# Decoder layer on eight cores: exponentials per PSUM bank over three banks, projection tiles on two banks, down weights issued later

## Chip, cores and metric

One Trainium2 chip (trn2), all eight cores. Each core computes two of the sixteen sequences by itself; no data passes between cores. The metric is the device time of the slowest core in microseconds. The profile is of one execution, on the slowest core.

## What is computed

One decoder layer on x of 16 sequences x 2048 positions x 1024 channels. Cut to its core:

```python
proj = x @ w_in                       # q, k, v of both mixers and the gates
# mixer A (8 heads of 64, 2 groups): three attentions, mixed by gates per head
o_cmp, probs = compressed_attention(q_nsa, k_cmp, v_cmp)      # 127 compressed blocks
idx = select_blocks(probs, S)                                 # top 8 of 32 blocks per position
o_slc = selected_attention(q_rot, k_s, v_s, idx)
o_win = window_attention(q_rot, k_w, v_w)                     # window of 512
y_a = gates[0] * o_cmp + gates[1] * o_slc + gates[2] * o_win
# mixer B: differential attention, causal, 4 heads of 2 x 64, values of 128
y_b = diff_attention(q_df, k_df, v_df, ...)
merged = gm[0] * (y_a @ w_branch_a) + gm[1] * (y_b @ w_branch_b)
h = layer_norm(ALPHA * x + merged @ w_o)
h = layer_norm(ALPHA * h + (silu(h @ w_gate) * (h @ w_up)) @ w_down)
```

## The kernel before

The program is written out by hand, engine by engine: `pe_program`, `act_program`, `dve_program`, `pool_program` and `sp_program` (TensorE, ScalarE, VectorE, GpSimd, SyncE) run the same stages for each of the core's two sequences, and semaphores order them. `tick(signal, point)` raises a semaphore when an instruction ends, `at(signal, point)` names what to wait for. An engine does its instructions in the order in which they are written. The stages are: x (load and transpose), np (projections of mixer A), na (sparse attention, with the projections of mixer B woven in), da (differential attention), mg (merge), wo (output projection and norm) and ff (feed-forward and norm).

PSUM has eight banks of 512 float32 columns; `pb(i)` is bank i. In the na stage `nsa_steps` makes a table of 248 steps for a sequence. A step is up to two banks of transposed scores of one head (`segs`, with the column `off` in the step's 1024), its `width` is 1024, 768 or 512 columns: 184 steps, 24 and 40. A step of compressed attention has one bank. `masked` steps are cut by GpSimd's `affine_select` before they are used. For step n the engines do:

- TensorE, `scores(n)` (L853 on): one to four matmuls (L863) into the pair of banks 0 and 1 or 2 and 3, by turns. It waits for the exponential of step n - 2 (signal `nexp`), and at a unit's start for `maskv`. At its last matmul it raises `nqk`.
- ScalarE, `act_na`: one ACTIVATE (L959) over the step's whole width, from both banks into the tile PT[n % 6], raises `nexp`.
- GpSimd, `pool_na`: the masks (L986, L990, L994), raises `nmask`.
- TensorE, `values(n)`, three steps later: matmuls of 65 or 97 columns (L883, L880) into banks 4, 5 and 6, which VectorE closes per head.

Into this are woven 56 projection tiles per sequence, `fill` (L914 on): tiles 0 to 15 are the values of mixer B (VD, L923), tiles 16 to 55 its queries and keys (L931). A tile is 8 matmuls of 512 columns, all into bank 7, cut into pieces: 2, 2, 2, 2 in the steps of tiles 0 to 15; 2, 1, 2, 1, 2 for tiles 16 to 23; from tile 24 on by turns 2, 2, 2, 2 and 3, 3, 2. The last piece of a tile stands behind `scores(n)`, the others behind `values(n - 3)`. After the exponential of the step with the last piece ScalarE copies the tile out (`dp_copy`: L1149 VD, L1156 draw, L1158 QD and KD), raising `dun_a`, and the first piece of the next tile waits for that. 32 steps of the 248 have no piece.

In the ff stage the hidden layer is done in two halves of 11 chunks. `pe_ff_tile` does a tile: 8 matmuls for the gate (L1593), 8 for the up part (L1598), 44 tiles to a half; then the down matmuls (L1624) run. GpSimd issues the weights: `ff_weights` one chunk `wgub` (L1575) into one of three buffers, when the chunk three back has been used; and eleven transfers of the half's down weights `WDN` (L1701), in `pool_ff` at jj == 2. In the first half the issue of chunks 0 to 2 comes earlier, in `pool_mg`.

## Time and profile before

| | us |
|---|---|
| median of 3 runs | 2706.57 (2704.85 to 2900.99) |
| the profiled execution | 2706.47 |
| its span, slowest core (core 2) | 2704.9 |
| spans of the eight cores | 2692.7 to 2704.9 |
| TensorE busy | 2412.9 (89%) |
| ScalarE busy | 1217.3 (45%) |
| VectorE busy | 1217.0 (45%) |
| GpSimd busy | 797.9 (29%) |

The span runs from the first to the last instruction; the time of an execution has a little around it. PE is TensorE, PEld its weight loads, ACT ScalarE, DVE VectorE, POOL GpSimd. The na stage of the first sequence lies at about 156 to 488 us, that of the second at about 1488 to 1820; the feed-forward stages begin near 910 and near 2240 us. The granted clock is 1.00 for full speed (2.4 GHz) and 0.50 for half (1.2 GHz). A busy share over a stretch says nothing of what an engine waits for: for that the idle time before a group, with what ended it, is to be read.

### The profile page before, as it was taken

The page shows a single profiled execution, that of the slowest core. Times are in us where ns is not written, and L with a number is a line of the kernel's source. Part 1 is how long each engine was busy: PE and PEld are TensorE (multiplying, and loading weights), DVE is VectorE, ACT ScalarE, POOL GpSimd, SP SyncE. Part 2 cuts the span into 40 slices and gives each one's busy share as a digit, 9 for nine tenths or more (in the row PEclk, how much of TensorE's full clock was granted, in tenths as well). Part 3 has the DMA queues.
Part 4 walks back from the last instruction along what each step waited for, and adds up shares of the span by engine and source line. Part 5 has one row for each costly group of instructions (what it writes and reads, how often), then busy time and mean ns, then how long its engine had stood idle before and what let it go on. Part 6 is the DMA issues. An engine that isn't in the chain of part 4 may idle for free.

```text
span 2704.9 us, 48562 instructions; the slowest of 8 cores (2692.7 to 2704.9 us)
## 1 busy us (share of the span) xinstructions
PE 2412.9 (89%) x16264; PEld 1236.6 (46%) x16544; DVE 1217.0 (45%) x2616; ACT 1217.3 (45%) x1578; POOL 797.9 (29%) x1427
## 2 busy tenths in 40 slices
PE   4978788888998899999979788888889988999998
PEld 2445455444444344444435454544444443444443
DVE  3755652344556412212675555524445662122237
ACT  2358768777414411011533686777772152100112
POOL 1133442333106500100641444424330163001018
PEclk9989999999999999999989898999999998999999
DMA  9520111601304532141673201116103216314302
GB/s 191 72 29 2 17 21 15 89 10 13 75 9 94 90 47 32 20 63 24 156 152 54 29 6 19 21 13 86 13 9 82 53 42 90 39 16 59 39 16 117
DMA packets 177470, 136.84 MB, mean 51 GB/s; under 512 B 89168, under 2 KB 162000, under 8 KB 176720
## 3 DMA queue, kind: packets, MB, share of 16 engines
q0 software_dynamic: 158736, 70.14, 22.2%
q1 hardware_dynamic: 18496, 63.59, 7.5%
q8 instruction: 142, 2.33, 0.4%
q14 instruction: 96, 0.79, 0.1%
HBM read 183.38 MB, written 16.78 MB: 74 GB/s over the span
## 4 chain that ended last, share of the span: by engine, by line
PE 71%; DVE 10%; ACT 8%; issue 7%; DMA 2%; POOL 1%; DVEq 0%; ACTq 0%; POOLq 0%; another core or an unknown queue 0%; SPq 0%
PE ps L1624 11%; PE ps L1593 11%; PE ps L1598 11%; PE ps L567 8%; PE ps L1189 4%; PE ps L863 4%; ACT PT L959 4%; PE ps L1203 3%; PE ps L931 3%; PE ps L1509 3%; PE ps L1173 2%; PE ps L1392 2%; PE ps L1384 2%; PE ps L883 2%; DMA xf<-x 1%
## 5 line engine op out<-in xcount | busy, mean ns | idle before, releaser
L959 ACT ACTIVATE PT<-ps 128x1024 bf16<-128x1024 f32 (+2 forms) x496 | 456.9, 937 | 159.7 <-PE ps L863 148.9
L1638 ACT ACTIVATE sgt<-ps 128x512 bf16<-128x512 f32 x176 | 105.1, 597 | 632.5 <-PE ps L1593 632.5
L1662 DVE TENSOR_TENSOR AT<-ps,sgt 128x512 bf16<-128x512 f32 x176 | 121.8, 692 | 510.8 <-PE ps L1598 480.2
L1593 PE MATMUL ps<-h1T,wgub 128*128 128x512 bf16 x1378 | 335.5, 384 | 12.9 <-DMA wgub<-wgu 11.3
L1598 PE MATMUL ps<-h1T,wgub 128*128 128x512 bf16 x1380 | 331.5, 380 | 1.5
L1252 ACT ACTIVATE DT<-ps 128x1024 bf16<-128x1024 f32 (+1 forms) x288 | 276.4, 979 | 100.5 <-PE ps L1173 99.0
L1624 PE MATMUL ps<-WDN,AT 128*128 128x512 bf16 x1377 | 304.7, 379 | 1.6
L990 POOL TENSOR_SCALAR_AFFINE_SELECT PT<-PT 128x128 bf16<-128x128 bf16 x512 | 147.8, 312 | 345.0 <-ACT PT L959 344.2
L1593 PEld LDWEIGHTS ps<-h1T,wgub 128*128 128x128 bf16 x1408 | 138.4, 99 | 178.8 <-issue 19.1
L1598 PEld LDWEIGHTS ps<-h1T,wgub 128*128 128x128 bf16 x1408 | 138.3, 98 | 168.1 <-issue 3.7
L931 PE MATMUL ps<-xT,dwbuf 128*128 128x512 bf16 x576 | 177.8, 385 | 37.9 <-ACT QD L1158 17.3
L1624 PEld LDWEIGHTS ps<-WDN,AT 128*128 128x128 bf16 x1408 | 137.2, 98 | 162.8
L1575 POOL DMA_DIRECT2D wgub<-wgu x44 | 38.5, 876 | 556.9 <-PE ps L1598 442.9
L883 PEld LDWEIGHTS ps<-VSW,PT 128*128 128x128 bf16 x3296 | 155.7, 99 | 89.2 <-issue 23.6
L1189 PE MATMUL ps<-VD,DT 128*128 128x129 bf16 x2176 | 180.9, 224 | 8.3 <-DVE ac L1318 5.2
L883 PE MATMUL ps<-VSW,PT 128*128 128x65 bf16 x3296 | 175.3, 196 | 11.9 <-POOL PT L990 6.2
L863 PE MATMUL ps<-Tq,KE 96*128 96x512 bf16 (+3 forms) x640 | 174.1, 353 | 5.2 <-ACT PT L959 4.1
L1189 PEld LDWEIGHTS ps<-VD,DT 128*128 128x128 bf16 x2176 | 135.2, 99 | 73.8 <-issue 51.8
L567 PE MATMUL ps<-xT,wbuf 128*128 128x512 bf16 x627 | 143.4, 387 | 22.2 <-SPq L560 11.0
L1203 PE MATMUL ps<-xT,mwbuf 128*128 128x512 bf16 x464 | 134.4, 386 | 12.3 <-ACT gth L1261 7.5
L1318 DVE COPY ac<-ps 128x387 f32<-128x387 f32 (+1 forms) x96 | 43.5, 510 | 179.4 <-PE ps L1189 178.3
L1509 PE MATMUL ps<-WO,MT 128*128 128x512 bf16 x500 | 117.9, 390 | 0.8 <-issue 0.2
(193 smaller groups left out, 3398.1 us busy)
## 6 DMA issues: line engine op xcount, KB each, us to landing
wgub<-wgu POOLq DMA_DIRECT2D x44, 512.0 KB, 5.6
xf<-x SPq DMA_DIRECT2D x32, 512.0 KB, 5.1
z2acc<-x SPq DMA_DIRECT2D x32, 512.0 KB, 7.4
out<-z2acc SPq DMA_DIRECT2D x32, 512.0 KB, 2.7
WDN<-wdn POOLq DMA_DIRECT2D x44, 256.0 KB, 10.7
mwbuf<-wgm POOLq DMA_DIRECT2D x32, 256.0 KB, 4.8
wbuf<-wn POOLq DMA_DIRECT2D x20, 256.0 KB, 7.9
dwbuf<-wd POOLq DMA_DIRECT2D x20, 256.0 KB, 4.3
```

What stands on the lines that cost most here:

```text
L567: mm = pe.matmul(pb(bank)[0:width, :], lhsT=w[:, k, :], rhs=xT[:, k, tg * 512:(tg + 1) * 512], start=k == 0, stop=k == 7)
L863: mm = pe.matmul(pb(b + off // 512)[:, off % 512:off % 512 + c1 - c0], lhsT=left, rhs=right, start=True, stop=True)
L883: mm = pe.matmul(pb(acc)[:, 65 * qb:65 * qb + 65], lhsT=p_, rhs=VSW[:, kb, v0 + g, 0:65], start=opens and c == c0, stop=closes and c + 128 ...
L931: mm = pe.matmul(pb(7), lhsT=dwbuf[i][:, k, :], rhs=xT[:, k, tg * 512:(tg + 1) * 512], start=k == 0, stop=k == 7)
L959: act.activation(out=PT[n % NPT][:, 0:st["width"]], in_=ps[:, b:b + 2, :].rearrange("p a b -> p (a b)")[:, 0:st["width"]], func=AF.Exp, sc ...
L1189: mm = pe.matmul(pb(4 + i // 3)[:, i % 3 * 129:i % 3 * 129 + 129], lhsT=DT[n % NDT][:, p0:p0 + 128], rhs=VD[:, kb, st["H"], 0:129], start= ...
L1203: mm = pe.matmul(pb(7), lhsT=mwbuf[t % 4][:, k, :], rhs=xT[:, k, tg * 512:(tg + 1) * 512], start=k == 0, stop=k == 7)
L1252: act.activation(out=DT[n % NDT][:].rearrange("p (c q) -> p c q", c=2)[:, :, 0:w], in_=ps[:, b:b + 2, 0:w], func=AF.Exp, scale=0.125).then ...
L1509: mm = pe.matmul(pb(b + hf), lhsT=MT[:, kc, tt * 128:(tt + 1) * 128], rhs=WO[:, kc, hf * 512:(hf + 1) * 512], start=kc == 0, stop=kc == 7)
L1593: mm = pe.matmul(pb(b), lhsT=wgub[j % 3][:, k, 0:128], rhs=h1T[:, k, cs], start=k == 0, stop=k == 7)
L1598: mm = pe.matmul(pb(b + 1), lhsT=wgub[j % 3][:, k, 128:256], rhs=h1T[:, k, cs], start=k == 0, stop=k == 7)
L1624: mm = pe.matmul(pb(b + hf), lhsT=AT[:, jj, tt * 128:(tt + 1) * 128], rhs=WDN[:, jj, hf * 512:(hf + 1) * 512], start=jj == 0, stop=jj == 10)
```

## The change

Four edits. The scores of the sparse attention go over banks 0, 1 and 2 in turn, bank by bank: `nsa_parts` gives each step its parts (bank and width), and a part waits for the exponential three parts back. Each part has its own exponential. Bank 3 is thereby free, and the projection tiles alternate between bank 3 (even) and bank 7 (odd), each waiting for the copy of the tile two back. The down weights are issued at jj == 5 in place of jj == 2. The masks and the values wait for a step's last part.

```diff
+def nsa_parts(steps):
+    out, q = [], 0
+    for st in steps:
+        out.append([((q + i) % 3, min(512, st["width"] - 512 * i)) for i in range(-(-st["width"] // 512))])
+        q += len(out[-1])
     return out
...
         def scores(n):
             st = steps[n]
-            b = 2 * (n % 2)
-            if n >= 2:
-                pe.wait_ge(*at("nexp", (s, n - 2)))
             if st["unit_starts"]:
                 pe.wait_ge(*at("maskv", st["unit"]))
             for kind, g, Q, hh, kb, c0, c1, off, mask, opens, closes in st["segs"]:
+                bank = parts[n][off // 512][0]
+                if off % 512 == 0:
+                    q = given.index((n, off // 512))
+                    if q >= 3:
+                        pe.wait_ge(*at("nexp", (s, *given[q - 3])))
...
-                mm = pe.matmul(pb(b + off // 512)[:, off % 512:off % 512 + c1 - c0], lhsT=left, rhs=right, start=True,
+                mm = pe.matmul(pb(bank)[:, off % 512:off % 512 + c1 - c0], lhsT=left, rhs=right, start=True,
                                stop=True)
-            mm.then_inc(*tick("nqk", (s, n)))
+                if off % 512 + c1 - c0 == parts[n][off // 512][1]:
+                    mm.then_inc(*tick("nqk", (s, n, off // 512)))
...
-            if k0 == 0 and m:
-                pe.wait_ge(*at("dun_a", (s, m - 1)))
+            if k0 == 0 and m > 1:
+                pe.wait_ge(*at("dun_a", (s, m - 2)))
...
-                    mm = pe.matmul(pb(7), lhsT=dwbuf[i][:, k, :], rhs=xT[:, k, tg * 512:(tg + 1) * 512], start=k == 0,
+                    mm = pe.matmul(pb(fill_bank(m)), lhsT=dwbuf[i][:, k, :], rhs=xT[:, k, tg * 512:(tg + 1) * 512], start=k == 0,
...
-            b = 2 * (n % 2)
-            act.wait_ge(*at("nqk", (s, n)))
-            if n >= NPT:
-                act.wait_ge(*at("npv", (s, n - NPT)))
-            act.activation(out=PT[n % NPT][:, 0:st["width"]],
-                           in_=ps[:, b:b + 2, :].rearrange("p a b -> p (a b)")[:, 0:st["width"]], func=AF.Exp,
-                           scale=0.125).then_inc(*tick("nexp", (s, n)))
+            for i, (bank, w) in enumerate(nsa_parts(steps)[n]):
+                act.wait_ge(*at("nqk", (s, n, i)))
+                if n >= NPT and i == 0:
+                    act.wait_ge(*at("npv", (s, n - NPT)))
+                act.activation(out=PT[n % NPT][:, 512 * i:512 * i + w], in_=pb(bank)[:, 0:w], func=AF.Exp,
+                               scale=0.125).then_inc(*tick("nexp", (s, n, i)))
...
-            pool.wait_ge(*at("nexp", (s, n)))
+            pool.wait_ge(*at("nexp", (s, n, len(nsa_parts(steps)[n]) - 1)))
...
+    def fill_bank(m):
+
+        return 7 if m % 2 else 3
...
-                if jj == 2:
+                if jj == 5:
                     if half:
                         pool.wait_ge(*at("dn", (s, 0, NTT - 1)))
```

On TensorE, around the start of a tile of KD in the first sequence's na stage (L863 scores, L931 projection piece, L883 values), before:

```order
1111 L931 MATMUL ps<-xT,dwbuf_148 128x512 x2
1112 L883 MATMUL ps<-VSW,PT_124 128x65 [waits s_nexp]
1113 L883 MATMUL ps<-VSW,PT_124 128x65 x7
1114 L863 MATMUL ps<-Tq_73,KW_77 128x256 [waits s_nexp]
1115 L863 MATMUL ps<-Tq_73,KW_77 128x256
1116 L863 MATMUL ps<-Tq_73,KW_77 128x384
1117 L863 MATMUL ps<-Tq_73,KW_77 128x128
1118 L883 MATMUL ps<-VSW,PT_125 128x65 [waits s_nmask]
1119 L883 MATMUL ps<-VSW,PT_125 128x65 x7
1120 L931 MATMUL ps<-xT,dwbuf_148 128x512 [waits s_dpa]
1121 L931 MATMUL ps<-xT,dwbuf_148 128x512 x2
```

And the same place now (L877 scores, L949 projection piece, L901 values):

```order
1056 L949 MATMUL ps<-xT,dwbuf_148 128x512 x2
1057 L901 MATMUL ps<-VSW,PT_124 128x65 [waits s_nexp]
1058 L901 MATMUL ps<-VSW,PT_124 128x65 x7
1059 L877 MATMUL ps<-Tq_73,KW_77 128x256 [waits s_nexp]
1060 L877 MATMUL ps<-Tq_73,KW_77 128x256
1061 L877 MATMUL ps<-Tq_73,KW_77 128x384 [waits s_nexp]
1062 L877 MATMUL ps<-Tq_73,KW_77 128x128
1063 L901 MATMUL ps<-VSW,PT_125 128x65 [waits s_nmask]
1064 L901 MATMUL ps<-VSW,PT_125 128x65 x7
1065 L949 MATMUL ps<-xT,dwbuf_148 128x512 [waits s_dpa]
1066 L949 MATMUL ps<-xT,dwbuf_148 128x512 x2
```

The order of the matmuls is the same. The second bank of the scores has a wait of its own for an exponential, and the wait `s_dpa` ahead of a tile now stands for the copy of two tiles ago.

On ScalarE, between two copies of the same stage, before:

```order
275 L1158 CAST QD<-ps 128x512 [waits s_dpp]
276 L959 ACTIVATE PT_124<-ps 128x1024 [waits s_nap]
277 L959 ACTIVATE PT_125<-ps 128x1024 [waits s_nap]
278 L959 ACTIVATE PT_126<-ps 128x768 [waits s_nap]
279 L959 ACTIVATE PT_127<-ps 128x1024 [waits s_nap]
280 L1158 CAST QD<-ps 128x512 [waits s_dpp]
```

Now:

```order
289 L1179 CAST QD<-ps 128x512 [waits s_dpp]
290 L977 ACTIVATE PT_124<-ps 128x512 [waits s_nap] x2
291 L977 ACTIVATE PT_125<-ps 128x512 [waits s_nap] x2
292 L977 ACTIVATE PT_126<-ps 128x512 [waits s_nap]
293 L977 ACTIVATE PT_126<-ps 128x256 [waits s_nap]
294 L977 ACTIVATE PT_127<-ps 128x512 [waits s_nap] x2
295 L1179 CAST QD<-ps 128x512 [waits s_dpp]
```

Four exponentials have become eight, and each has its own wait.

On GpSimd, from the last rows of the norm in wo to the first loads of the ff stage, before:

```order
423 L1476 TENSOR_TENSOR z2acc_197<-z2acc_197,lng_200 128x1024
424 L1701 DMA WDN_220<-wdn 128x2x512 x11
425 L1575 DMA wgub0_217<-wgu 128x8x256
426 L1575 DMA wgub1_218<-wgu 128x8x256
427 L1575 DMA wgub2_219<-wgu 128x8x256
428 L1575 DMA wgub0_217<-wgu 128x8x256
```

Now:

```order
423 L1497 TENSOR_TENSOR z2acc_197<-z2acc_197,lng_200 128x1024
424 L1596 DMA wgub0_217<-wgu 128x8x256
425 L1596 DMA wgub1_218<-wgu 128x8x256
426 L1596 DMA wgub2_219<-wgu 128x8x256
427 L1722 DMA WDN_220<-wdn 128x2x512 x11
428 L1596 DMA wgub0_217<-wgu 128x8x256
```

The eleven transfers of the down weights have moved behind the loads of chunks 3, 4 and 5; in the second half of the stage they move behind three more chunks in the same way.

## Rows read from the trace of the kernel before

**Rows 1.** Windows of na: us, busy of PE, PEld, DVE, ACT, POOL; clock, DMA.

```profile
156.00:325.00 169.00, 135.28 (x1411) 81.27 (x1435) 96.71 (x300) 126.37 (x155) 71.76 (x206) 0.94 0.17 19
325.00:492.00 167.00, 140.11 (x1437) 83.18 (x1462) 68.88 (x246) 124.25 (x152) 61.69 (x194) 0.97 0.14 17
```

**Rows 2.** Groups by line and form: busy us, mean ns | idle before, releasers.

```profile
L959 ACT ACTIVATE PT<-ps 128x1024 bf16<-128x1024 f32 x368 | 373.9, 1027 | 135.2 <-PE ps L863 127.2 <-PE ps L883 3.7 <-issue 0.3
...
L1593 PE MATMUL ps<-h1T,wgub 128*128 128x512 bf16 x1378 | 335.5, 384 | 12.9 <-DMA wgub<-wgu 11.3
...
L931 PE MATMUL ps<-xT,dwbuf 128*128 128x512 bf16 x576 | 177.8, 385 | 37.9 <-ACT QD L1158 17.3 <-ACT KD L1158 12.4 <-ACT draw L1156 4.9
...
L923 PE MATMUL ps<-wdv,xT 128*128 128x512 bf16 x230 | 72.5, 388 | 10.9 <-ACT VD L1149 8.4 <-DVE ybf L1086 0.7 <-issue 0.4
```

**Rows 3.** Waits over the whole span: us in total, times, longest.

```profile
PE ps L863 <- ACT PT L959: 9.7, 22, 1.9
```

**Rows 4.** Timeline of TensorE, na stage: start, us, work [idle before].

```profile
402.31 0.59 PE L931 MATMUL ps<-xT,dwbuf 128*128 128x512 bf16 x2 [0.41 <-ACT KD L1158]
...
404.67 0.60 PE L863 MATMUL ps<-Tq,KE 96*128 96x512 bf16 x2
405.10 0.60 PE L931 MATMUL ps<-xT,dwbuf 128*128 128x512 bf16 x2
405.54 0.40 PE L883 MATMUL ps<-VSW,PT 128*128 128x65 bf16 x8
405.78 0.59 PE L863 MATMUL ps<-Tq,KE 96*128 96x512 bf16 x2
...
407.28 0.59 PE L931 MATMUL ps<-xT,dwbuf 128*128 128x512 bf16 x2 [0.66 <-ACT QD L1158]
...
411.36 0.59 PE L931 MATMUL ps<-xT,dwbuf 128*128 128x512 bf16 x2 [0.55 <-ACT QD L1158]
...
439.94 0.38 PE L931 MATMUL ps<-xT,dwbuf 128*128 128x512 bf16 x1 [0.55 <-ACT KD L1158]
```

**Rows 5.** Timeline of ScalarE, the same stage.

```profile
326.08 0.60 ACT L959 ACTIVATE PT<-ps 128x512 bf16<-128x512 f32 x1 [0.21 <-PE ps L863]
326.58 0.58 ACT L1158 CAST QD<-ps 128x512 bf16<-128x512 f32 x1
...
405.42 1.02 ACT L959 ACTIVATE PT<-ps 128x1024 bf16<-128x1024 f32 x1 [0.42 <-PE ps L863]
406.34 0.58 ACT L1158 CAST QD<-ps 128x512 bf16<-128x512 f32 x1
406.80 1.04 ACT L959 ACTIVATE PT<-ps 128x1024 bf16<-128x1024 f32 x1
...
410.63 0.58 ACT L1158 CAST QD<-ps 128x512 bf16<-128x512 f32 x1
```

**Rows 6.** Timeline of GpSimd and TensorE at the start of ff, both sequences.

```profile
936.24 0.90 POOL L1575 DMA_DIRECT2D wgub<-wgu  x1 [7.82 <-PE ps L1598]
...
949.28 3.57 PE L1593 MATMUL ps<-h1T,wgub 128*128 128x512 bf16 x8 [6.69 <-DMA wgub<-wgu]
952.64 2.00 PE L1598 MATMUL ps<-h1T,wgub 128*128 128x512 bf16 x8
...
2274.73 3.57 PE L1593 MATMUL ps<-h1T,wgub 128*128 128x512 bf16 x8 [4.62 <-DMA wgub<-wgu]
...
2281.09 1.89 PE L1593 MATMUL ps<-h1T,wgub 128*128 128x512 bf16 x8
```

**Rows 7.** DMA issues: whole span; 935:944; 960:1070 (KB each, median us to landing).

```profile
WDN<-wdn POOLq DMA_DIRECT2D x44, 256.0 KB, 10.7
...
wgub<-wgu POOLq DMA_DIRECT2D x3, 512.0 KB, 12.1
...
wgub<-wgu POOLq DMA_DIRECT2D x8, 512.0 KB, 5.5
```

**Rows 8.** Window behind the second sequence's wait for wgub, columns as rows 1.

```profile
2274.70:2280.70 6.00, 5.97 (x15) 2.08 (x16) 0.00 (x0) 0.60 (x1) 0.00 (x0) 0.50 0.91 124
```

More of the change, by code:

```diff
@@ L293, in nsa_steps @@
             n, k = n + 1, k + piece
+    return out
+def nsa_parts(steps):
[3 more added lines that the diff above has]
+        q += len(out[-1])
     return out
@@ L847, in pe_na @@
         steps = nsa_steps(s)
+        parts = nsa_parts(steps)
+        given = [(n, i) for n in range(len(steps)) for i in range(len(parts[n]))]
         def scores(n):
             st = steps[n]
-            b = 2 * (n % 2)
-            if n >= 2:
-                pe.wait_ge(*at("nexp", (s, n - 2)))
             if st["unit_starts"]:
@@ L862, in scores @@
                     right = Tq[h][0:96, Q * 512 + c0:Q * 512 + c1]
-                mm = pe.matmul(pb(b + off // 512)[:, off % 512:off % 512 + c1 - c0], lhsT=left, rhs=right, start=True,
+                mm = pe.matmul(pb(bank)[:, off % 512:off % 512 + c1 - c0], lhsT=left, rhs=right, start=True,
                                stop=True)
-            mm.then_inc(*tick("nqk", (s, n)))
+                if off % 512 + c1 - c0 == parts[n][off // 512][1]:
+                    mm.then_inc(*tick("nqk", (s, n, off // 512)))
         def values(n):
             st = steps[n]
-            pe.wait_ge(*at("nmask" if st["masked"] else "nexp", (s, n)))
+            if st["masked"]:
+                pe.wait_ge(*at("nmask", (s, n)))
+            else:
+                pe.wait_ge(*at("nexp", (s, n, len(parts[n]) - 1)))
             for kind, g, Q, hh, kb, c0, c1, off, mask, opens, closes in st["segs"]:
@@ L922, in fill @@
                 for k in range(k0, k1):
-                    mm = pe.matmul(pb(7), lhsT=xT[:, k, m * 128:(m + 1) * 128], rhs=wdv[:, k, :], start=k == 0,
+                    mm = pe.matmul(pb(fill_bank(m)), lhsT=xT[:, k, m * 128:(m + 1) * 128], rhs=wdv[:, k, :], start=k == 0,
                                    stop=k == 7)
@@ L1148, in dp_copy @@
         if m < NTT:
-            act.copy(out=VD[:, m, :, 0:128], in_=pb(7).rearrange("p (h e) -> p h e", h=4)).then_inc(
+            act.copy(out=VD[:, m, :, 0:128], in_=pb(fill_bank(m)).rearrange("p (h e) -> p h e", h=4)).then_inc(
                 *tick("dun_a", (s, m)))
@@ L1155, in dp_copy @@
                 act.wait_ge(*at("drot", (s, "dp", m - 1)))
-            act.copy(out=draw[:], in_=pb(7)).then_inc(*tick("dun_a", (s, m)))
+            act.copy(out=draw[:], in_=pb(fill_bank(m))).then_inc(*tick("dun_a", (s, m)))
         else:
-            act.copy(out=(QD if u < 6 else KD)[:, (u - 2) % 4, tg * 512:(tg + 1) * 512], in_=pb(7)).then_inc(
+            act.copy(out=(QD if u < 6 else KD)[:, (u - 2) % 4, tg * 512:(tg + 1) * 512], in_=pb(fill_bank(m))).then_inc(
                 *tick("dun_a", (s, m)))
```

## The prediction

> **What bounds the kernel now.** I read the windows first. In the sparse-attention stage of the first sequence TensorE is busy 135.28 of 169.00 us and then 140.11 of 167.00, ScalarE 126.37 and 124.25 [rows 1]. No other stage is touched by the first three edits, and the second sequence repeats the first. The reader is to see there that TensorE is the fuller engine but has some 30 us of holes in each half, and that ScalarE has 43. So the question is which wait makes the holes.
>
> The groups by line answer that. The projection matmuls that are woven into the stage waited 17.3 + 12.4 + 4.9 us for ScalarE's copy out of the one bank they share (QD, KD and draw), and L923 waited 8.4 us for its copy (VD): 43.0 us in all, over both sequences [rows 2]. The scores matmuls waited only 9.7 us for the exponentials [rows 3]. The rest of the holes (DVE closing a head, masks, the start of a unit) is untouched.
>
> The 43.0 is somewhat too high. The program has 2 x 40 x 8 = 640 matmuls at L931 and the group has 576, so one in ten lacks a record. Where the lacking one is the first after a wait, the wait reads 0.22 too long: at 407.28 a piece of three stands as x2 and its wait as 0.66 [rows 2, 4]. Of the nine such waits between 402.31 and 439.94 us (0.41 the first, 0.55 the last) three are of that sort; the mean of the nine is then 0.47 us, and the sum some 37 us.
>
> **The cycle around one copy.** The timeline of TensorE gives, start to start, 0.43 for a pair of scores matmuls (404.67 to 405.10), 0.44 for two projection matmuls, 0.24 for the values (405.54 to 405.78) [rows 4]. A step with two projection matmuls is 1.10 us, one with three 1.32. Hand-overs: the scores end at 404.67 + 0.60 = 405.27 and the exponential starts at 405.42; the copy ends at 410.63 + 0.58 = 411.21 and the matmul starts at 411.36. That is 0.15 us either way [rows 4, 5]. On ScalarE an exponential of 1024 columns takes 1.02 us, but the next instruction starts after 0.92; a copy of 512 gives way after 0.46; an exponential of 512 takes 0.60 and the next starts after 0.50 [rows 5].
>
> Before, ScalarE does exponential and then copy, 0.92 + 0.58 after the scores came in, and TensorE reaches the next tile's first matmul before that: the wait. Now the next tile goes to the other bank and waits for the copy of two tiles ago, which is 3 to 5 steps old. All 37 us of these waits go (43 by the rows as they stand).
>
> **What replaces them.** Two parts of the change work against this.
>
> The split exponential. 2 x (184 + 24) = 416 exponentials wider than a bank become two (368 of 1024 columns in the group) [rows 2]. By duration two of 0.60 against one of 1.027 is +0.17, by the interval 2 x 0.49 against 0.92 is +0.06 us each. These are the two bounds: 25 or 71 us on ScalarE, over four half-stages that have some 43 us free each. I take 0.06, as it is the interval that counts when ScalarE has a queue. Where ScalarE has none, the first half starts as soon as its bank is full, 0.22 us before the second matmul would have let it, and the whole is ready about 0.15 earlier. Only where no projection piece stands between steps (some 32 of 248 steps per sequence) or pieces are one and two matmuls is ScalarE the slower; that costs 0.06 at most there, 1 to 2 us a sequence, and nothing where the old ring of two pairs was itself late.
>
> The Trainium skill weighs this differently. "ScalarE: Activation LUTs", section "What ACT_TABLE_LOAD costs", gives 186 ns + 0.833 ns a column for such an ACTIVATE, and back-to-back ones overlapping by about 93 ns. By that a split costs 93 ns, 39 us on ScalarE for 416; the trace agrees with the duration (1,027 ns against 1,039) and shows a smaller cost of the split (0.06).
>
> The ring of three. Before, scores of step n waited for the exponential of n-2. Now the second half of step n waits for the first half of n-1. Count from the start of a step's first scores matmul: 0.38 until its result, 0.15, exponential 0.60, 0.15, so the bank is free at 1.28; TensorE wants it at 1.10 + 0.22 = 1.32. In a regular step it just fits, by 0.04 us. After a copy it doesn't: ScalarE is then free for the next step's first half only at 0.53 + 0.49 + 0.49 + 0.46 = 1.97, which is done at 2.57 and seen at 2.72, while TensorE wants the bank at 2.42 (steps of two matmuls) or 2.63 (one of three): a new wait of 0.31 or 0.09 us. Behind it in TensorE's order stand that step's scores, values and the next projection piece, so it is paid. In the second half of the stage the two patterns alternate, mean 0.20 per copy: 64 copies x (0.47 - 0.20) = 17 us gained in both sequences. In the first half, where the old waits are 13.3 us by the rows and about 11.5 corrected, pieces of one or two make ScalarE the slower engine half of the time (5 x 0.98 + 0.46 = 5.36 against 5.1 on TensorE); I keep 5 of them. Less 2 for the exposed splits, the stage gives 20 us. Its ends are 43 (no new wait) and -36, a 0.1 us stall at each of some 360 steps with two halves and a projection piece.
>
> **The down weights.** TensorE needs wgub 3 at 942.59 us, gets it at 949.28 and waited 6.69 us. The second sequence waits 4.62 at 2274.73: together the 11.3 of the group [rows 2, 6]. The wgub transfer was issued at 936.24 behind the eleven WDN transfers and the three wgub of that stretch took 12.1 us to land, while those issued with an empty queue take 5.5 [rows 6, 7]. With WDN behind the three wgub issues, 936.24 + 5.5 = 941.7, 0.9 us before it is needed; the second sequence has the same margin. So both waits go. After them the granted clock stood at half, 0.50, that is 1.2 GHz, for a while [rows 8]: the eight matmuls at 949.28 took 3.36 us to 952.64 where eight at 0.216 (two take 0.43) take 1.73, and the sixteen from 2274.73 took 6.36 to 2281.09 in place of 3.45 [rows 4, 6]. That is 1.6 + 2.9 = 4.5 us more. Sum 15.8, I take 15.
>
> What is queued behind the moved WDN: its eleven issues keep GpSimd for under 10 us (0.90 for one of wgub, which is twice as large) [rows 6], and wgub 6 comes 3.45 x 4 = 13.8 us later, with 27 us more until its use; WDN itself lands 10.7 us after issue in the median [rows 7] and is used after 32 more tiles of 3.45, 110 us on. The second half of the FFN has the same room. Cost: none. Bounds of this part: 0 and 15.8.
>
> **Sum.** 2706.47 (the profiled execution; the median of the runs is 2706.57, the same) - 20 - 15 - 1 for the earlier masks = 2670 us, 1.3% less. A measurement of this kernel can tell about 2% from no change, so this would read as "within".
>
> **Rivals.**
> - *The ring of three costs nothing*: ScalarE starts 0.22 us earlier and the lag after a copy is absorbed. Then 37 to 43 go, and 2706.5 - 40 - 16 = 2650 us. For it: the holes that ScalarE has (43 us per half) [rows 1]. Against: 2.42 against 2.72 above.
> - *The attention stage gives nothing*: new waits on the banks eat all of the old ones, as ScalarE's load grows by 25 to 71 us. Then only the weights count: 2691 us. For it: the margin of 0.04 us. By the Trainium skill's rule above, four steps with a copy take ScalarE 4 x 1.01 + 0.46 = 4.5 us where TensorE needs 4.4, which leans this way by 0.1 us at every second copy, 6 us in all: 2676.
> - *The weights give nothing*, as wgub lands late behind something else: 2685 us. Against: 5.5 us in eight of eight later loads.
> - *Slower*: the loop bank, exponential, bank is longer than 1.32 us in every regular step, say 1.52, because a wait in the midst of a scores pair also holds up the second weight load. Then 360 steps x 0.2 = 72 us come on top while 37 + 15 go: 2727; with 0.3 us 2763, more than 2% over. It decides from 0.14 us per step on. Against: the hand-overs of 0.15 are measured in both directions [rows 4, 5].
>
> **How the numbers follow.** My forecast 0.50, the free ring 0.20, nothing from attention 0.18, nothing from the weights 0.05, slower ring 0.07. Faster by over 2% means under 2652.4: half of the free ring and a tail of mine, 0.12. Slower by over 2% means over 2760.7: the hard half of the slower ring, 0.03. Within: 0.85. The range runs from 5 us under the free ring's 2650, for its upper sum of 43, to just over the case without attention, 2695; what is left out (weights and attention both failing, the slower ring, a ring better than free) is under 2 in 10.
>
> **What would show it.** Right: the waits of L931 and L923 for QD, KD, draw and VD gone; the waits of the scores matmuls for the exponentials up from 9.7 us to some 25 to 35, most of them on the second matmul of a pair right after a copy; the stage 8 to 12 us shorter per sequence; two exponentials of 512 start 0.49 apart; no wait for wgub near 943 and no half clock after it. Wrong: scores waits over 60 us (slower ring), or under 12 (free ring); ScalarE's interval at 0.55 or more; wgub landing in over 7 us.

## The result, and the profile after

The changed kernel takes 2671.06 us (median of three executions, 2670.76 to 2671.68) against 2706.57. The ratio is 0.9872 with a 95% interval of 0.9844 to 0.9901, 1.3% faster. Executions in which the cores of one die ran at a lower clock (here a fourth one, of 3015.92 us) are not compared, here and below. The profiled execution took 2671.68 us, 34.8 less than the one of before; its slowest core is core 1, its span 2670.2.

Cutting each span at the first recorded matmul of each stage says where the 34.8 us came from (a first matmul without a record moves a cut by 0.2 us):

| slowest core, us | before (core 2) | after (core 1) | difference |
|---|---|---|---|
| na, both sequences | 335.3 + 336.7 | 321.9 + 323.5 | -26.6 |
| wo and ff, both sequences | 1126.4 | 1119.8 | -6.6 |
| the rest | | | -1.5 |

Over all eight cores the mean na stage went from 337.1 to 322.2 us (319.6 to 324.3 on the single cores now), and the mean of wo and ff, both sequences together, became 9.2 us shorter.

Groups by line and form of the kernel after, as [rows 2]: busy us, mean ns, idle before.

```profile
L977 ACT ACTIVATE PT<-ps 128x512 bf16<-128x512 f32 x864 | 464.8, 612 | 113.9 <-PE ps L877 107.5 <-issue 0.2 <-PE ps L901 0.2
L1614 PE MATMUL ps<-h1T,wgub 128*128 128x512 bf16 x1408 | 337.7, 383 | 5.8 <-DMA wgub<-wgu 5.8
...
L949 PE MATMUL ps<-xT,dwbuf 128*128 128x512 bf16 x640 | 191.7, 385 | 0.0
...
L941 PE MATMUL ps<-wdv,xT 128*128 128x512 bf16 x256 | 79.0, 391 | 0.0
```

The two projection groups (L949 and L941, once L931 and L923) wait for nothing at all: 43.0 us of idle time have become 0.0. The down weights' edit took only half of its wait: 11.3 has become 5.8.

Waits of TensorE over the whole span of the kernel after, as [rows 3].

```profile
PE ps L898 <- DVE ysum L1055: 16.5, 16, 1.6
...
PE ps L877 <- ACT PT L977: 7.5, 13, 1.7
```

By this row the scores matmuls wait no longer for the exponentials than before (9.7). It misleads, as the timeline of TensorE shows at a place like that of [rows 4]:

```profile
418.18 0.60 PE L877 MATMUL ps<-Tq,KE 96*128 96x512 bf16 x2
418.62 0.59 PE L949 MATMUL ps<-xT,dwbuf 128*128 128x512 bf16 x2
419.05 0.40 PE L901 MATMUL ps<-VSW,PT 128*128 128x65 bf16 x8
419.29 0.60 PE L877 MATMUL ps<-Tq,KE 96*128 96x512 bf16 x2
419.73 0.41 PE L901 MATMUL ps<-VSW,PT 128*128 128x65 bf16 x8
419.97 0.59 PE L949 MATMUL ps<-xT,dwbuf 128*128 128x512 bf16 x2
420.40 0.90 PE L877 MATMUL ps<-Tq,KE 96*128 96x512 bf16 x2
```

and that of ScalarE (as [rows 5]):

```profile
418.71 1.08 ACT L977 ACTIVATE PT<-ps 128x512 bf16<-128x512 f32 x2 [0.32 <-PE ps L877]
419.69 0.59 ACT L1179 CAST KD<-ps 128x512 bf16<-128x512 f32 x1
420.15 4.28 ACT L977 ACTIVATE PT<-ps 128x512 bf16<-128x512 f32 x8
```

A pair of scores takes 0.60 us. The pair at 420.40, the second one behind the tile that ended at 418.62 and was copied at 419.69, takes 0.90: its second matmul started 0.52 after the first in place of 0.22, so 0.30 late. The row has no wait, because the first matmul's 0.38 us cover most of the gap, and the 0.14 that are left are not listed. The trace has what it waited for: the exponential at 420.15, the first behind the copy and the one that frees this bank, ended at 420.78, 0.14 before the matmul's start at 420.92. The new wait is there, where the prediction put it and, in this pair, with the size that it gave.

The same blindness had made the old waits look small. TensorE before, the rows ahead of the first wait of [rows 4]:

```profile
401.12 0.60 PE L863 MATMUL ps<-Tq,KW 96*128 96x256 bf16 x4
401.56 0.34 PE L883 MATMUL ps<-VSW,PT 128*128 128x65 bf16 x6
```

Six values matmuls, 0.03 apart (eight give way after 0.24), let the next start at 401.56 + 0.18 = 401.74. It started at 402.31, so 0.57 late, where the row says 0.41. Start to start, over the weight loads of the whole stage (2,888 in each sequence, no record missing), the interval from values to projection fell from 29.8 to 4.5 us in the first sequence and from 29.1 to 4.4 in the second. So the copy waits behind values alone were 50 us, where the rows have 43 for all of them. In the same count the interval inside the scores of a step rose from 49.6 to 81.2 and from 50.0 to 80.4. A weight load can start early while its matmul does not, so the whole account is better made with the starts of the matmuls: how much later each starts than the spacing that it keeps when nothing holds it (0.22 us behind 512 columns, 0.03 behind 65; where the kernel before lacks a record, its start was put in from the weight load).

| later than the undisturbed spacing, us, both sequences, slowest core | before | after | difference |
|---|---|---|---|
| first matmul of a projection tile | 54.1 | 0.3 | -53.8 |
| second bank of the scores, second step behind a tile's end | 0.4 | 16.0 | +15.6 |
| second bank of the scores, other steps | 4.4 | 18.6 | +14.2 |
| first scores matmul of a step | 29.3 | 18.2 | -11.1 |
| all others (values, compressed values, transposes) | 82.5 | 90.6 | +8.1 |
| sum | 170.7 | 143.7 | -27.0 |

Only the second line is the wait that the prediction describes. That the copy causes it can be seen in the runs below that take the copies of tiles 24 to 55 out of this place, by a later copy or by VectorE: the lateness in the second steps of those tiles falls from 4.6 to 0.5 to 0.7 us per sequence. Of the third line 10.3 us (1.5 before) stand in steps that have no projection piece ahead of them. There ScalarE is the slower engine: two exponentials take it 0.98 us, a pair of scores and the values take TensorE 0.67 (0.43 + 0.24).

Windows of na, first sequence, its two halves, columns as [rows 1].

```profile
153.90:320.00 166.10, 141.42 (x1422) 80.14 (x1423) 95.68 (x301) 132.11 (x259) 72.68 (x204) 0.92 0.18 19
320.00:475.00 155.00, 141.03 (x1468) 81.17 (x1465) 67.95 (x245) 128.19 (x254) 60.27 (x193) 0.98 0.14 17
```

In windows with nearly the same work, TensorE's holes are 25 and 14 us where they were 34 and 27 [rows 1]; part of the old ones are matmuls without a record.

TensorE at the start of ff, as [rows 6]:

```profile
927.70 3.16 PE L1614 MATMUL ps<-h1T,wgub 128*128 128x512 bf16 x8 [3.22 <-DMA wgub<-wgu]
930.66 2.35 PE L1619 MATMUL ps<-h1T,wgub 128*128 128x512 bf16 x8
932.84 1.89 PE L1614 MATMUL ps<-h1T,wgub 128*128 128x512 bf16 x8
...
2241.20 2.54 PE L1614 MATMUL ps<-h1T,wgub 128*128 128x512 bf16 x8 [2.58 <-DMA wgub<-wgu]
2243.53 2.97 PE L1619 MATMUL ps<-h1T,wgub 128*128 128x512 bf16 x8
```

GpSimd there:

```profile
918.44 0.98 POOL L1596 DMA_DIRECT2D wgub<-wgu  x1 [22.56 <-PE ps L1619]
921.59 0.87 POOL L1596 DMA_DIRECT2D wgub<-wgu  x1 [2.17 <-PE ps L1619]
925.03 0.87 POOL L1596 DMA_DIRECT2D wgub<-wgu  x1 [2.56 <-PE ps L1619]
925.89 7.78 POOL L1722 DMA_DIRECT2D WDN<-wdn  x11
```

and the DMA issues of 915 to 928 us, columns as [rows 7]:

```profile
wgub<-wgu POOLq DMA_DIRECT2D x3, 512.0 KB, 9.0
```

Chunk 3, the first of the three, is issued ahead of the down weights, as intended, but lands 9.0 us later and not 5.5. And the granted clock falls to half again: the window 928.16 to 931.57 stands at 0.50.

```profile
928.16:931.57 3.41, 3.41 (x10) 1.17 (x9) 0.00 (x0) 0.56 (x1) 3.41 (x6) 0.50 1.27 157
```

The sixteen matmuls from 927.70 take 5.14 us to 932.84 where 3.46 are the rule, and those from 2241.20 lose as much, 3.4 us together. The rest is 5.8 + 3.4 = 9.2 of the 15.8 us; 6.6 were gained, which is the difference of the table.

### The profile page after: what moved, and what is told of

Its sections match the earlier page's. It is cut to its first block, busy times and chain, and to the rows that moved or that the text cites. A ratio compares the mean times of both kernels' runs of the same rounds, so it can differ in the third digit from the quotient of the medians.

```text
span 2670.2 us, 50086 instructions; the slowest of 8 cores (2654.4 to 2670.2 us)
## 1 busy us (share of the span) xinstructions
PE 2436.6 (91%) x16544; PEld 1228.2 (46%) x16544; DVE 1214.6 (45%) x2616; ACT 1235.0 (46%) x1994; POOL 797.0 (30%) x1427
## 4 chain that ended last, share of the span: by engine, by line
PE 76%; DVE 11%; issue 5%; ACT 4%; DMA 2%; POOL 1%; DVEq 1%; POOLq 0%; ACTq 0%; SPq 0%
PE ps L1645 11%; PE ps L1614 11%; PE ps L1619 11%; PE ps L577 8%; PE ps L877 6%; PE ps L1210 4%; PE ps L949 4%; PE ps L1224 4%; PE ps L901 3%; PE ps L1530 3%; PE ps L1194 2%; PE ps L1405 2%; PE ps L1413 2%; PE ps L941 2%; DMA xf<-x 1%
## 5 line engine op out<-in xcount | busy, mean ns | idle before, releaser
L977 ACT ACTIVATE PT<-ps 128x512 bf16<-128x512 f32 (+1 forms) x912 | 476.9, 601 | 113.9 <-PE ps L877 107.5
L1614 PEld LDWEIGHTS ps<-h1T,wgub 128*128 128x128 bf16 x1408 | 138.1, 99 | 172.1 <-issue 11.5
L877 PE MATMUL ps<-Tq,KE 96*128 96x512 bf16 (+3 forms) x640 | 188.3, 357 | 8.8 <-ACT PT L977 3.6
L949 PE MATMUL ps<-xT,dwbuf 128*128 128x512 bf16 x640 | 191.7, 385 | 0.0
L901 PEld LDWEIGHTS ps<-VSW,PT 128*128 128x128 bf16 x3296 | 153.0, 99 | 70.4 <-issue 22.4
L901 PE MATMUL ps<-VSW,PT 128*128 128x65 bf16 x3296 | 175.0, 195 | 10.9 <-POOL PT L1007 5.8
L577 PE MATMUL ps<-xT,wbuf 128*128 128x512 bf16 x640 | 144.3, 386 | 21.5 <-SPq L570 11.1
L1224 PE MATMUL ps<-xT,mwbuf 128*128 128x512 bf16 x512 | 146.1, 388 | 8.7 <-ACT gth L1282 8.6
```

The source lines that it names most:

```text
L577: mm = pe.matmul(pb(bank)[0:width, :], lhsT=w[:, k, :], rhs=xT[:, k, tg * 512:(tg + 1) * 512], start=k == 0, stop=k == 7)
L877: mm = pe.matmul(pb(bank)[:, off % 512:off % 512 + c1 - c0], lhsT=left, rhs=right, start=True, stop=True)
L901: mm = pe.matmul(pb(acc)[:, 65 * qb:65 * qb + 65], lhsT=p_, rhs=VSW[:, kb, v0 + g, 0:65], start=opens and c == c0, stop=closes and c + 128 ...
L949: mm = pe.matmul(pb(fill_bank(m)), lhsT=dwbuf[i][:, k, :], rhs=xT[:, k, tg * 512:(tg + 1) * 512], start=k == 0, stop=k == 7)
L977: act.activation(out=PT[n % NPT][:, 512 * i:512 * i + w], in_=pb(bank)[:, 0:w], func=AF.Exp, scale=0.125).then_inc(*tick("nexp", (s, n, i)))
L1224: mm = pe.matmul(pb(7), lhsT=mwbuf[t % 4][:, k, :], rhs=xT[:, k, tg * 512:(tg + 1) * 512], start=k == 0, stop=k == 7)
```

## The experiments

There were twelve more runs, each beside the kernel before on the same chip. Ratios are to that kernel, with their 95% interval; times are medians of the runs that the ratio compares; stage lengths are means over the eight cores, for the first and the second sequence.

**One part alone.** The down weights alone, in the kernel before:

```diff
-                if jj == 2:
+                if jj == 5:
```

> The kernel before with the down weights moved to jj == 5 alone. Theory (the four parts add up; the wait for wgub falls from 4.6-6.7 us to about 3 per sequence and the half clock after it is shorter): 6 to 8 us less than before, near 2699. Rival (the weights owe their gain to the shorter attention stage, which shifts the cores against each other): under 2 us. My forecast before the result (all of the wait gone): 15 us less, 2691.

Measured: 2692.5 us, 0.9952 (0.9935 to 0.9970), na unchanged at 337.6 and 336.3, wo and ff 558.5 and 552.8 in the mean against 564.6 and 557.3. By the ratio the edit alone is worth 13 us (8 to 18 by its interval), nearer to the 15 of the prediction than to the 6 to 8 expected here. Chunk 3 landed in 5.4 to 7.9 us and the cores waited 0 to 2.1 us for it. In the mean over the cores wo and ff are 10.6 us shorter here, and 9.2 in the changed kernel: the 13 and the 6.6 differ mostly by which core is the slowest and how late its loads land.

The split and the ring, without the second projection bank and without the moved weights; first with a ring of four banks:

```diff
-        out.append([((q + i) % 3, min(512, st["width"] - 512 * i)) for i in range(-(-st["width"] // 512))])
+        out.append([((q + i) % 4, min(512, st["width"] - 512 * i)) for i in range(-(-st["width"] // 512))])
...
-                    if q >= 3:
-                        pe.wait_ge(*at("nexp", (s, *given[q - 3])))
+                    if q >= 4:
+                        pe.wait_ge(*at("nexp", (s, *given[q - 4])))
...
-            if k0 == 0 and m > 1:
-                pe.wait_ge(*at("dun_a", (s, m - 2)))
+            if k0 == 0 and m:
+                pe.wait_ge(*at("dun_a", (s, m - 1)))
...
-        return 7 if m % 2 else 3
+        return 7
```

> One exponential per bank, scores rotating over four banks (0 to 3), projection tiles on bank 7 alone as before, down weights as before. Theory: a split costs ScalarE 0.05 to 0.06 us, but each step's exponential ends some 0.15 us earlier and so does the copy behind it; the 112 copy waits shorten by 0.1 each: 8 to 14 us less than before, near 2696. Rival (splitting costs what the durations say, 0.17 each, with ScalarE near its bound): 10 us or more above before.

Measured: 2696.6 us, 0.9965 (0.9953 to 0.9977), na 332.4 and 332.3. Then with the ring of three, that is with the last two pieces of the diff alone:

> As the last kernel, but the scores rotate over three banks; projection tiles on bank 7 alone. Theory (the ring of three only bites after a copy for which TensorE did not wait): with the copy waited for, TensorE wants the bank 1.38 us after the copy began and has it after 1.21, so no new wait: within 3 us of the ring of four. Rival (the ring of three costs in every regular step): 15 us or more above it.

Measured: 2696.1 us, 0.9962 (0.9948 to 0.9977), na 332.7 and 331.6. So the split gains some 10 us by itself, and with one projection bank the fourth bank is worth nothing. A part of the gain can be seen in TensorE's waits with the split and four banks:

```profile
PE ps L949 <- ACT QD L1179: 12.1, 28, 0.6
...
PE ps L949 <- ACT KD L1179: 8.2, 24, 0.6
```

and in those of the kernel with the weights alone, whose exponentials are whole:

```profile
PE ps L931 <- ACT QD L1158: 17.3, 30, 0.8
...
PE ps L931 <- ACT KD L1158: 12.4, 28, 0.7
```

The exponentials start as soon as one bank is full, so the copy behind them is done earlier and the mean wait falls from 0.58 to 0.43 us (QD). By the starts of the matmuls, against the kernel before, the tiles' first matmuls are 10 us less late and the steps' first scores matmuls 15 less, as half an exponential now frees the bank that they wait for; the second banks of the scores are 8 us later and all others 10. So the earlier copies are one of two gains, and how the 10 us of the whole divide between them is not shown. The Trainium skill has the cost and the gain of a split in "Perfetto Trace Analysis", section "Optimizing Scalar/DVE Operations": an instruction of ScalarE on PSUM has about 51 ns of access overhead, and breaking instructions up may pay where ScalarE isn't saturated but makes another engine wait. The runs agree with both: neighbouring exponentials of 512 columns without idle time between them start 494 ns apart in the median of 515 (two are 0.99 against 0.92 for a whole one, 0.07 more; the copy at 419.69 starts 0.98 after the pair at 418.71, 0.06 more), and the split saved some 10 us all the same.

All but the weights:

```diff
-                if jj == 5:
+                if jj == 2:
```

> The changed kernel with the down weights back at jj == 2. Theory (parts add up): 26 to 30 us less than before, near 2678; the attention stage some 322 us per sequence against 337, and the waits for wgub back at 4 to 7 us. Rival (the gain of the stage depends on the weights' place): the stage is 330 us or longer.

Measured: 2678.7 us, 0.9899 (0.9878 to 0.9920), 27 us gained, na 321.7 and 322.3. The two projection banks thus add 17 us to the split's 10. The whole change's 34.8 is some 5 less than 13 + 27. The intervals of the three ratios (5, 6 and 8 us to either side) are too wide to say that anything is missing, and with a maximum over eight cores gains need not add up.

**Is the ring late?** With a ring of two banks the bank would be late in every step:

```diff
-        out.append([((q + i) % 3, min(512, st["width"] - 512 * i)) for i in range(-(-st["width"] // 512))])
+        out.append([((q + i) % 2, min(512, st["width"] - 512 * i)) for i in range(-(-st["width"] // 512))])
...
-                    if q >= 3:
-                        pe.wait_ge(*at("nexp", (s, *given[q - 3])))
+                    if q >= 2:
+                        pe.wait_ge(*at("nexp", (s, *given[q - 2])))
```

> The changed kernel with the scores over two banks (0 and 1) only. Theory: the bank of a step's second half comes free when the second exponential of the step before is seen, 1.77 us after that step began, while TensorE wants it at 1.32: some 0.45 us in each of the 200 steps with two halves where it isn't already waiting, 120 to 180 us more than the changed kernel. Rival (hand-overs are hidden by the queue of TensorE): under 60 us more.

Measured, in one execution: 2736.9 us, na 355.9 and 354.3, +66 us against the changed kernel. The loop works in the direction that the cycle count gave, at about half the price that I had put on it, and so nearer to the rival's bound of 60 us than to the 120 to 180 of the theory. TensorE there, with a copy just ahead of the first pair of scores and none ahead of the second:

```profile
411.37 0.69 PE L877 MATMUL ps<-Tq,KE 96*128 96x512 bf16 x2
411.90 0.40 PE L901 MATMUL ps<-VSW,PT 128*128 128x65 bf16 x8
412.14 0.59 PE L949 MATMUL ps<-xT,dwbuf 128*128 128x512 bf16 x2
412.65 0.86 PE L877 MATMUL ps<-Tq,KE 96*128 96x512 bf16 x2
```

0.69 and 0.86 in place of 0.60: late by 0.09 and 0.26 within the pair, and by 0.08 at the start of the second (412.14 + 0.43 = 412.57 would be in time). These two steps thus lose 0.1 and 0.3 us, most of it where the cycle count has it, and not only behind a copy. Over the stage the second banks of the scores are 38.6 us late per sequence, against 16.7 in the changed kernel on the first sequence.

**Can the new wait be avoided?** It arises since the copy stands between two steps' exponentials. First it was put behind the first exponential of the next step:

```diff
-            if st["fill"] and st["fill"][2] == 8:
-                dp_copy(s, st["fill"][0])
...
+                if i == 0 and n and steps[n - 1]["fill"] and steps[n - 1]["fill"][2] == 8:
+                    dp_copy(s, steps[n - 1]["fill"][0])
```

> The changed kernel, but ScalarE's copy of a projection tile stands behind the first exponential of the next step instead of before it. Theory (the ring wait comes from the first half of the next step being queued behind the copy; the bank of a second half is wanted only 0.7 us later): the stretched pairs of scores matmuls after a copy (0.90 us in place of 0.60) mostly go, what stays is up to 0.18 one step later where pieces are of two matmuls; the attention stage is 4 to 8 us shorter per sequence, the time 2656 to 2664. Rival (ScalarE as a whole is the bound of these stretches, so its order doesn't matter): within 3 us of the changed kernel.

Measured: 2680.8 us, 0.9915 (0.9883 to 0.9948), na 330.1 and 328.6. The fix failed: the intervals inside the scores of a step fell (81.2 to 74.6 and 80.4 to 75.4), but the stage grew by 6 to 8 us. Nearly all of the loss came between 262 and 313 us, where tiles 16 to 23 are copied to draw. Two runs took the tiles apart, with the same edit under a condition on the tile. Only tiles 16 to 23 later:

> The changed kernel with the later copy for tiles 16 to 23 alone (the eight per sequence that go through draw and wait for the rotary of the tile before). By my theory that the loss of the later copy sits here, the na stage is 326 to 331 us per sequence against 322, and the time 2678 to 2688. By the rival (the loss is spread over all copies) na is 321 to 324 and the time within 4 us of the changed kernel's 2671.

Measured: 2680.9 us, 0.9902 (0.9886 to 0.9917), na 329.0 and 328.6: all of the loss sits there. Only tiles 24 to 55 later:

> The changed kernel with one thing more: ScalarE copies a projection tile out behind the first exponential of the NEXT step, but only for tiles 24 to 55 (queries and keys that go straight to QD and KD). My theory of why the later copy lost: it was good in the loop of tiles 24 to 55 (scores pairs 5 to 7 us shorter per sequence) and lost 8 to 9 us per sequence in tiles 16 to 23, where the copy also waits for VectorE's rotary. By it this kernel is 2655 to 2666 us, the na stage 317 to 320 us per sequence, 2 to 5 under the changed kernel's 322. Rival: the later copy costs as much elsewhere as the pair waits give back (the step's second exponential and so the values come 0.46 us later); then 2669 to 2678 and na 321 to 325.

Measured: 2676.6 us, 0.9879 (0.9860 to 0.9898), na 321.5 and 322.0, the same as the changed kernel. Here the rival was right. The intervals inside the scores again gave 5.9 and 4.3 us per sequence less, and those behind them (projection to scores 2.1 and 2.1 longer, scores to values, to compressed values and to transposes 3.3 and 1.5, values 0.9 and 1.6) took nearly all of it back.

What loses in tiles 16 to 23 wasn't what I had expected (the copy's wait for the rotary). One place shows it. With tiles 16 to 23 later, timeline of core 4:

```profile
286.00 0.33 PE L898 MATMUL ps<-VC,PT 128*128 128x97 bf16 x4 [1.57 <-DVE ysum L1057]
286.70 0.60 ACT L977 ACTIVATE PT<-ps 128x512 bf16<-128x512 f32 x1 [1.87 <-PE ps L877]
287.20 0.58 ACT L1179 COPY draw<-ps 128x512 f32<-128x512 f32 x1
287.95 0.69 DVE L645 TENSOR_TENSOR dtmpA<-draw,ropec 128x512 f32<-128x512 f32 x1 [2.10 <-ACT draw L1179]
292.14 0.48 PE L898 MATMUL ps<-VC,PT 128*128 128x97 bf16 x4 [2.85 <-DVE r L1038]
```

The changed kernel, same core, same work:

```profile
282.41 0.60 ACT L1177 COPY draw<-ps 128x512 f32<-128x512 f32 x1
283.18 0.72 DVE L645 TENSOR_TENSOR dtmpA<-draw,ropec 128x512 f32<-128x512 f32 x1
283.21 0.33 PE L898 MATMUL ps<-VC,PT 128*128 128x97 bf16 x4 [1.06 <-DVE ysum L1055]
287.97 0.33 PE L898 MATMUL ps<-VC,PT 128*128 128x97 bf16 x4 [1.60 <-DVE r L1036]
```

Where the next step's scores are themselves held up (TensorE stands for `ysum`), a copy tied to them comes 1.2 us behind TensorE's resumption in place of 0.8 ahead of it. VectorE, idle for 2.10 us, then starts the rotary late, and the closing of a head (`r`) stands behind the rotary in its order: TensorE waits 2.85 for it, and 1.60 in the changed kernel.

Another way is to take the copies of tiles 24 to 55 off ScalarE; VectorE does them, and those who waited for the copy wait for its signal:

```diff
+            if done and done[2] == 8 and done[0] >= NTT + 8:
+                m = done[0]
+                u, tg = DP_TILES[m - NTT]
+                dve.wait_ge(*at("dproj", (s, m)))
+                dve.tensor_copy(out=(QD if u < 6 else KD)[:, (u - 2) % 4, tg * 512:(tg + 1) * 512],
+                                in_=pb(fill_bank(m))).then_inc(*tick("dun_c", (s, m)))
```

> The changed kernel with the 32 copies per sequence of the tiles from 24 on (QD and KD) made by VectorE in place of ScalarE. Theory: ScalarE has 0.46 us less to do per tile, the ring waits in the second half of the stage go, the stage is 5 to 9 us shorter per sequence there and the same in its first half; the time 2654 to 2662. Rival (what bounds the second half is not ScalarE but the hand-over loop of 1.28 us in every step): under 3 us in all.

Measured: 2678.6 us (two runs, 15 us apart), 0.9897 (0.9832 to 0.9962), na 326.7 and 326.4, 4 us longer per sequence than the changed kernel. TensorE's waits for VectorE:

```profile
PE ps L898 <- DVE ysum L1055: 22.1, 18, 2.5
PE ps L929 <- DVE ybf L1103: 11.5, 6, 2.4
PE ps L919 <- DVE nsel L1076: 10.0, 6, 2.6
```

In the changed kernel they are 16.5, 8.6 and 1.5. VectorE is busy 47% of the span here and yet has no room at the places where it matters.

**Why does wgub still come late?** The down weights further away:

```diff
-                if jj == 5:
+                if jj == 8:
```

> The changed kernel with the down weights at jj == 8. In the changed kernel wgub 3 lands 9.0 and 8.2 us after its issue on the slowest core and 5.5 to 6 on the fastest. Theory (on the slowest core it shares HBM with the WDN transfers of the cores ahead, which now come 41 us later): it lands in under 7 us on all cores, the wait on the slowest core is under 1 us, and the time is 3 to 6 us less, near 2667. Rival (three wgub issues 3.45 us apart delay each other on all eight cores at once): landing and waits stay as they are, the time within 1 us of the changed kernel.

Measured: 2670.9 us, 0.9868 (0.9839 to 0.9897), as the changed kernel. Chunk 3 lands in 5.5 to 8.3 us, and four cores still wait about 2 us. The down weights are not what is left. Next, the three chunks issued one at a time:

```diff
+                if half == 0 and jj in (4, 5):
+                    pool.wait_ge(*at(f"wgub{(jj - 1) % 3}", (s, jj - 1)))
                 if half or jj >= 3:
                     ff_weights(s, 11 * half + jj)
```

> The changed kernel with one thing more: in the first half of the feed-forward stage GpSimd issues chunk 4 only when chunk 3 has landed, and chunk 5 only when chunk 4 has. Theory: what is left of the wait for wgub is the overlap of three transfers of 512 KB issued 3.3 us apart; issued alone chunk 3 lands in 5.2 to 6.0 us on all cores in place of 7.6 to 9.3, no core waits for it over 0.3 us in either sequence and none has the half clock behind it, and the time is 2 to 6 us under the changed kernel run beside it. Rival: the landing is slow because all eight cores load at that moment or because of something else; then it stays over 7 us, the waits stay at 1 to 3 us, and the time is the same.

and beside it the changed kernel once more:

> The changed kernel itself, unaltered, as the neighbour of the kernel with spaced chunks on the same chip: 2668 to 2674 us, ratio 0.986 to 0.989; wgub 3 lands in 7.6 to 9.3 us on the slowest core, and TensorE waits 1 to 3 us for it.

Measured: spaced 2667.3 us, 0.9858 (0.9842 to 0.9875), the fastest of all; unaltered 2674.5 us, 0.9883 (0.9863 to 0.9902), na 321.6 and 322.8 as the first time. The intervals overlap a little: a gain of some us is likely, its size is open. GpSimd of core 1 with the spacing:

```profile
919.30 0.98 POOL L1596 DMA_DIRECT2D wgub<-wgu  x1 [22.55 <-PE ps L1619]
925.77 0.87 POOL L1596 DMA_DIRECT2D wgub<-wgu  x1 [5.49 <-PE ps L1619]
931.88 0.87 POOL L1596 DMA_DIRECT2D wgub<-wgu  x1 [5.24 <-DMA wgub<-wgu]
```

and the issue of chunk 3 there (915 to 924 us):

```profile
wgub<-wgu POOLq DMA_DIRECT2D x1, 512.0 KB, 5.9
```

Of the sixteen loads of chunk 3 (eight cores, two sequences) thirteen now land in 5.5 to 6.5 us and three in 7.5 to 7.6; of the unaltered kernel beside it ten in 5.6 to 6.6 and six in 7.1 to 8.5. Five cases still have a wait above 0.3 us (0.5 to 1.8), where eight had one (0.7 to 2.7). So the theory is right for a part of what was left, and its claim that no wait stays was wrong. Why three loads take 7.5 with nothing else of their core on the way isn't settled; the other cores' loads may be it, and that wasn't tried.

## Why the prediction was right or wrong

The time was 2671.1 where 2670 was forecast, and that agreement is luck: the attention stage gained more than was forecast and the weights less. The steps that failed are the weights' term (15 against 6.6), the sizes inside the stage's term (20 against 27), and the claim that 1.3% can't be told from no change.

- *The copy waits all go*: right, in every row. Mis-sized: I took the 43.0 of the rows down to 37, while the sum beside it uses 64 x 0.47 = 30 and 11.5, so 41.6; start to start they were 54. I corrected for the records that are missing, and not for the idle time that a matmul's tail hides, 0.16 of 0.57 in the row shown. Over the 32 tiles of the second half the mean is 0.56 in place of 0.47.
- *A split costs 0.06 us*: right (0.06 to 0.07). That it gives much more than it costs was only half seen: "ready about 0.15 earlier" stands in the prediction, and no gain was drawn from it. By the runs with one projection bank it is 10 us. The 2 us for the exposed splits were too few: the second banks of steps without a copy two steps back are 14.2 us later, most of it where no projection piece stands, and the steps' first matmuls are 11.1 less late.
- *The ring of three brings a new wait of 0.31 behind a copy of a two-matmul step*: right in place, and in the pair shown in size (0.30). In total it is 15.6 us in both sequences where 64 copies at a mean of 0.20, and 6.5 in the first half, made 19: the first half measured 6.5, the second 9.2 in place of 12.8.
- *Stage minus 20, and minus 1 for the masks*: measured -27 on the slowest core (26.6 between the recorded matmuls, 27.0 with the missing one put in), -30 in the mean over the cores. The forecast misses 12 us of copy waits and takes 4 too many for the ring; the waits that it left out or put at 2 came to 11, and so it is only 7 off. Up to the end of tile 23 the stage gained 4.6 and 2.5 us per sequence (2.5 forecast), beyond it 9.0 and 10.9 (8.5 forecast).
- *Scores waits up to 25 to 35 us in the row*: failed. The row says 7.5, and by my own criterion (under 12) this would have meant the free ring. The criterion was wrong, not the wait: the tail of the matmul ahead hides 0.16 of each such wait, and what is left is mostly too short to be listed.
- *The weights minus 15, with 5.5 us to land*: this step failed, 6.6 us on the slowest core and 9.2 in the mean. The 5.5 was read from loads 13.8 us apart; these three are 3.3 apart, and on the slowest core the first took 9.0 and 8.2. The margin was 0.9 us, smaller than that difference.
- *Half clock gone*: failed with it, 3.4 us are left.
- *WDN and chunk 6 later cost nothing*: right. WDN landed by 952.6 us, chunk 6 took 12.0, and no wait belongs to either.
- *The chances*: 0.85 lay on a change that would read as none, and that was the wrong call. I had written that about 2% can be told from none. The interval of the ratio is 0.6% wide and leaves 1 out clearly; my own forecast of 1.3% was a change that this measurement can see. The forecast of the time should have said faster.

Of the rivals the free ring (2650) is excluded by the 15.6 us of new waits behind copies; the slower ring (0.14 us and more in every step) by pairs of 0.60 in regular steps (418.18, 419.29) and by 2696.6 us with four banks against 2696.1 with three.

## What to carry to other kernels

Size a wait by start-to-start intervals of the waiting engine against the same pattern with no wait, not by its idle time: behind short matmuls the idle row was low by 0.16 us a time, and it didn't show a wait of 0.30 in the midst of a pair at all. Then divide what the count gives by the place in the program: only half of the new waits inside scores pairs stood where the ring's cycle puts them. Take a transfer's landing time from transfers issued as densely as the ones in question, and compare it with the margin. A wait that is removed from an engine's order often comes back at the next producer: three attempts to take the last one away moved 4 to 7 us per sequence and kept none, so look who is late next before moving a copy, and say beforehand how small a change the measurement can tell.

## What was not expected of the hardware

- In four profiled executions TensorE stood still once early in the da stage of the first sequence, with no semaphore in the trace that it waited for: 9.55 us with tiles 24 to 55 copied later, 5.7 with the spaced chunks, 4.6 with the down weights at jj == 8, 4.3 and 3.8 on two cores of the kernel without the weights' edit, each time on the slowest core or one of the two that tie for it. The longest two are a quarter and a sixth of what the whole change gains. The row of the first:

```profile
502.44 1.01 PE L1226 MATMUL ps<-xT,mwbuf 128*128 128x512 bf16 x2 [9.55 <-issue]
```

The trace has a likely cause. A DMA queue of the kind "instruction" (q8) brings 16 KB about every 11 us. On that core it brought nothing from 464.3 to 500.0 us, while GpSimd's loads of 1 MB (WA, WB, WO) kept the DMA engines full, and TensorE went on 2.5 us after it came. Over all eight cores of all fourteen traces the seven longest such pauses at this place (28.2 to 35.7 us) are the seven cases in which TensorE stood for more than 1.5 us without a semaphore, and the longer the pause, the longer it stood (2.2 to 9.55 us); with 27.8 us and less none did. That TensorE ran out of instructions fits this; no run tested it, for example by issuing those loads later.

- The half clock (1.2 GHz) stood again behind a wait of 3.22 us and behind one of 2.58, as it had behind 6.69 and 4.62 [rows 6, 8]; what it cost was 1.7 us each time, against 1.6 and 2.9 before. A short stall is thus paid more than once: 5.8 us of waiting brought 3.4 of slow matmuls.
